# Residual rows straight into the residual buffer, weights and constants by other transfers, half of the squares on ScalarE

## The edit

Four things are changed, and the tables of the planner with them.

1. The rows for the residual sum are loaded into `xh` (a step `xres`, issued some steps after the store of the rows that lay there, and waiting for that store), and the sum is formed in place. `xr` serves the norm only.
2. Each weight row of 4096 elements is read as four parts of 1024, which lie 16 elements apart in DRAM.
3. Fourteen small constants come as two packed transfers; the large mask `c_cmask` has a semaphore of its own, waited for at the first scores.
4. The square of every second relu tile is done by ScalarE, the others stay with GpSimd.

The planner no longer holds the output projection back for the `xr` buffers, does not begin a norm sequence in the middle of another, and has other numbers in PATIENCE and in all of COURSE.

```diff
+                if st[0] == "store" and st[1] + 1 < NT:
+                    rows_due.append(((st[1] + 1, st[2]), RES_LATER))
...
-                    if n >= 1:
-                        u = xnum[n, "r", t]
-                        dve.wait_ge(*tok["xr", u])
-                        dve.wait_ge(*tok["stored", n - 1, t])
-                    else:
+                    dve.wait_ge(*tok["xh", n, t])
+                    if n == 0:
...
-                        add = xr[u % 2][:, cs_] if n >= 1 else xh[:, t, cs_]
-                        dve.tensor_tensor(xh[:, t, cs_], add, bank[b], ALU.add).then_inc(*up("dve_res"))
+                        dve.tensor_tensor(xh[:, t, cs_], xh[:, t, cs_], bank[b], ALU.add).then_inc(*up("dve_res"))
...
+                elif kind == "xres":
+                    _, n, t = st
+                    r0 = n % NCH * CH + t * 128
+                    sp.wait_ge(*tok["stored", n - 1, t])
+                    sp.dma_start(xh[:, t, :], x_d[n // NCH, r0:r0 + 128, :]).then_inc(*up(f"xh_in{t}", 16))
...
-                    pool.dma_start(slot, wt_d[cache_row[kind] - 1]).then_inc(*up(name, 16))
+                    pool.dma_start(slot.rearrange("p (a n) -> p a n", a=PARTS),
+                                   wt_d[cache_row[kind] - 1, :, :, 0:4096 // PARTS]).then_inc(*up(name, 16))
...
-                    for dst, key in ((ident, "c_ident"), (rt, "c_rt"), (onesb, "c_ones"), (ones4, "c_ones4"),
-                                     (selbias, "c_selbias")):
-                        pool.dma_start(dst, cd[key]).then_inc(*up("ident_in", 16))
+                    pool.dma_start(packa, packa_d).then_inc(*up("ident_in", 16))
...
+                    pool.dma_start(packb, packb_d).then_inc(*up("const_sw", 16))
+                    tok["const", 0] = at("const_sw")
                     load(2)
                     pool.dma_start(QT[64:96, :, :], cd["c_cmask"].unsqueeze(1).broadcast_to([32, 12, CH])
-                                   ).then_inc(*up("const_sw", 16))
-                    tok["const", 0] = at("const_sw")
+                                   ).then_inc(*up("cmask_in", 16))
...
+                    if fs % 2:
+                        p, i = fc // 2, fc % 2 * 4 + fs
+                        if i <= 1 and "actT_read" in tok:
+                            act.wait_ge(*tok["actT_read"])
+                        act.wait_ge(*tok["relu", n, fc, fs])
+                        act.activation(actT[:, i, :], relu_t[fs % 2], AF.Square).then_inc(*up("act_up"))
+                        tok["actT", n, p, i] = tok["relu_read", fs % 2] = at("act_up")
...
-                elif kind == "up":
+                elif kind == "up" and st[3] % 2 == 0:
...
-        if (st[0] == "wout" or st[0] == "ln" and st[2] == "x") and st[1] >= 1 and len(xuses) >= 2 and xuses[-2] not in past:
+        if st[0] == "ln" and st[3] == 0 and norms[-1][3] < 3:
+            return False
+        if st[0] == "ln" and st[2] == "x" and st[1] >= 1 and len(xuses) >= 2 and xuses[-2] not in past:
             return False
```

More of the change, by code:

```diff
@@ L93, in _consts @@
     return c
+LOADED = ("c_cos", "c_sin", "c_cmask", "c_E", "c_dmatp", "c_zeta8", "c_xi", "c_gam")
 TASKS = ("kc", "kA", "kB", "q0A", "q0B", "q1A", "q1B", "rqA", "rqB", "rkA", "rkB")
@@ L104 @@
 NSLOT = 5
+RES_LATER = 6
+PARTS = 4
+GAP = 16
+PACKB = 1700
 RING = {"S": (0, 3), "P": (3, 2), "F": (5, 3)}
@@ L531, in step @@
                 b, done = self.dense(1.71, self.get("feat", n, "m", t), self.get("w", (f"O{nh}", n)))
-                done = self.run("dve", 0.72, done, self.get("xr", self.x) if n >= 1 else 0.0)
+                done = self.run("dve", 0.72, done, self.get("xh", t))
                 self.put(done, *b)
             self.put(done, "res", n, t)
-            if n >= 1:
-                self.put(done + 5.0, "xr", self.x + 2)
-                self.x += 1
         elif kind == "up":
@@ L543, in step @@
             self.put(done, *b)
-            done = self.run("pool", 1.1, done)
+            done = self.run("act", 0.6) if fs % 2 else self.run("pool", 1.1, done)
             self.put(done, "relu", fs % 2)
@@ L550, in step @@
             self.put(done, *b)
+            if st[2] == 3 and st[4] == 1:
+                self.put(done + 9.0, "xh", st[3])
 SPAN = 215.0
-PATIENCE = (19.8, 46.2, 36.1, 79.7, 17.3, 24.3, 35.4, 1666.8)
+PATIENCE = (22.8, 76.2, 74.7, 142.2, 20.6, 24.5, 29.0, 11164.2)
 COURSE = {
     "a": (
[4 rows of a table removed]
[4 rows of a table added]
     ),
     "r": (
[4 rows of a table removed]
[4 rows of a table added]
     ),
     "f": (
[4 rows of a table removed]
[4 rows of a table added]
     ),
     "x": (
[4 rows of a table removed]
[4 rows of a table added]
     ),
     "j": (
[4 rows of a table removed]
[4 rows of a table added]
     ),
     "c": (
[4 rows of a table removed]
[4 rows of a table added]
     ),
     "e": (
[4 rows of a table removed]
[4 rows of a table added]
     ),
@@ L641, in emit @@
             xuses.append(("lnr",) + st[1:])
-        if st[0] == "wout" and st[1] >= 1:
-            xuses.append(st)
         clocks.keep()
@@ L691, in build @@
     x_d = din("x", [NB, S, D])
[L692 to L695, removed]
+    wb_d = din("w_b", [128, PARTS, 2240 // PARTS + GAP])
+    wt_d = din("w_tiles", [25, 128, PARTS, 4096 // PARTS + GAP])
+    packa_d = din("packa", [128, 512])
+    packb_d = din("packb", [128, PACKB])
     lnw1_d = din("ln1_t", [128, 8])
@@ L698, in build @@
     qkw_d = din("qkw_t", [128, 5])
-    pek_d = din("pek_t", [128, 16])
-    pev_d = din("pev_t", [128, 16])
     retw_d = din("retw", [1, 512])
-    cd = {k: din(k, v.shape) for k, v in consts.items() if not k.startswith("_")}
+    cd = {k: din(k, v.shape) for k, v in consts.items() if k in LOADED}
     out_d = nc.dram_tensor("out", [NB, S, D], F32, kind="ExternalOutput").ap()
@@ L712, in sb @@
             return es.enter_context(nc.sbuf_tensor("sb_" + name, list(shape), dt))[:]
[L714 to L717, removed]
+        packa = sb("packa", [128, 512], BF16)
+        ident, rt, onesb, ones4 = (packa[:, 128 * i:128 * i + 128] for i in range(4))
         cos = sb("cos", [128, CH], F32)
         sin = sb("sin", [128, CH], F32)
[L720 to L723, removed]
+        packb = sb("packb", [128, PACKB], BF16)
+        tri = packb[:, 0:256].rearrange("p (a q) -> p a q", a=2)
+        ovl = packb[:, 256:384].rearrange("p (c j) -> p c j", c=4)
+        cvalid = packb[:, 384:388]
+        pek = packb[:, 388:404]
+        pev = packb[:, 404:420]
+        wk2 = packb[:, 420:548].rearrange("p (a d) -> p a d", a=2)
+        wv2 = packb[:, 548:676].rearrange("p (a d) -> p a d", a=2)
+        selbias = packb[:, 676:1188].rearrange("p (t j) -> p t j", t=16)
+        chot = packb[:, 1188:1700].rearrange("p (c j) -> p c j", c=4)
         vcmpT = chot[0:64, 0:2, :]
-        selbias = sb("selbias", [128, 16, 32], BF16)
         dmatp = sb("dmatp", [128, 4, 128], F32)
@@ L732, in build @@
         qkw = sb("qkw", [128, 5], F32)
-        pek = sb("pek", [128, 16], BF16)
-        pev = sb("pev", [128, 16], BF16)
         retw = sb("retw", [128, 512], F32)
-        wk2 = sb("wk2", [128, 2, 64], BF16)
-        wv2 = sb("wv2", [128, 2, 64], BF16)
         epsb = sb("epsb", [128, 1], F32)
@@ L805, in build @@
         bankh = [b.bitcast(BF16) for b in bank]
-        names = ["const_in", "const_sw", "dve_init", "xr_in0", "xr_in1", "xh_in0", "xh_in1", "xh_in2", "xh_in3", "cs_in", "e_in0", "e_in1",
+        names = ["const_in", "const_sw", "cmask_in", "dve_init", "xr_in0", "xr_in1", "xh_in0", "xh_in1", "xh_in2", "xh_in3", "cs_in", "e_in0", "e_in1",
                  "x_out0", "x_out1", "x_out2", "x_out3", "mv_k0", "mv_k1", "mv_q00", "mv_q01", "mv_q10", "mv_q11",
@@ L869, in stored_at @@
             return 1 if kind in PROJ_KEYS else 0
-        xuse = [st[1:] if st[0] == "ln" else st[1:2] + ("r",) + st[2:]
-                for st in plan if ((st[0] == "ln" and st[2] == "x") or st[0] == "wout") and st[1] >= 1]
+        xuse = [st[1:] for st in plan if st[0] == "ln" and st[2] == "x" and st[1] >= 1]
         xnum = {u: i for i, u in enumerate(xuse)}
@@ L876, in order @@
         def order():
+            rows_due = []
             for st in plan:
+                if rows_due and rows_due[0][1] <= 0:
+                    yield ("xres",) + rows_due.pop(0)[0]
+                rows_due = [(row, left - 1) for row, left in rows_due]
                 yield st
-                use = st[1:] if st[0] == "lnr" and st[2] == "x" else (st[1], "r", st[2]) if st[0] == "wout" else None
-                if st[0] == "init":
+                if st[0] == "store" and st[1] + 1 < NT:
+                    rows_due.append(((st[1] + 1, st[2]), RES_LATER))
+                use = st[1:] if st[0] == "lnr" and st[2] == "x" else None
+                if st[0] == "init2":
                     yield ("xl", 0)
@@ L1042, in pe_program @@
                     if stage == "c" and r == 0:
+                        if n == 0:
```

(57 more changed lines are left out.)

## The computation

```python
xn = rms_norm(h, ln1_w)
proj = xn @ w_in                       # 2840 columns: q, three k/v pairs, gates, retention q, k, v, gate
o_nsa = nsa_mixer(...)                 # compressed, selected and sliding-window attention, gated
o_ret = retention_mixer(...)           # 4 heads, chunkwise with a decayed state
mix = jnp.concatenate([o_nsa, o_ret], axis=-1)
h = h + mix @ w_out                    # the residual rows are x itself
hn = rms_norm(h, ln2_w)
h = h + jnp.square(jax.nn.relu(hn @ w_up)) @ w_down
```

## Where the time went without the edit

| | before |
|---|---|
| time, median of 3 | 1979.98 us (1975.65 to 1981.73) |
| the profiled execution: its own time | 1975.25 us |
| the profiled execution: span of its slowest core | 1973.9 us |
| TensorE busy | 1797.2 us (91%) |
| VectorE busy | 1102.0 us (56%) |
| ScalarE busy | 1003.3 us (51%) |
| GpSimd busy | 433.0 us (22%) |
| loads of weights from float32 (GpSimd's queue) | 32 of 1 MB (as bf16) |
| loads of rows into `xr` | 56 of 512 KB |

### Profiler output for the unedited kernel

The page is one execution under the profiler, slowest core; times in us unless marked ns, Lnnn a source line. Parts: engine busy times, 40 slices in busy tenths (PEclk is TensorE's granted clock), DMA queues, the critical chain, the costliest instruction groups (busy, mean ns, idle before and its releaser), DMA issues.

```text
span 1973.6 us, 44785 instructions; the slowest of 8 cores (1963.1 to 1973.9 us)
## 1 busy us (share of the span) xinstructions
PE 1797.2 (91%) x13696; PEld 966.1 (49%) x13696; DVE 1102.0 (56%) x2585; ACT 1003.3 (51%) x2065; POOL 433.0 (22%) x421
## 2 busy tenths in 40 slices
PE   3656879998999999999999999999999999999799
PEld 2234435544554555555544455555645555554344
DVE  5457656756666456563666568565656544532222
ACT  3345545565554748557553455546554755552311
POOL 2020042033011420122222311214011320221122
PEclk9779999999999999999999999999999999999899
DMA  9776497877744544334363465434443334224442
GB/s 182 148 192 140 110 197 204 234 169 187 238 150 152 180 153 144 137 118 158 133 218 133 172 201 207 135 124 155 162 164 125 134 108 172 88 109 142 155 144 91
DMA packets 69329, 308.89 MB, mean 157 GB/s; under 512 B 13648, under 2 KB 25072, under 8 KB 40304
## 3 DMA queue, kind: packets, MB, share of 16 engines
q1 hardware_dynamic: 60864, 269.95, 40.4%
q0 software_dynamic: 8240, 36.09, 11.0%
HBM read 288.03 MB, written 43.57 MB: 168 GB/s over the span
## 4 chain that ended last, share of the span: by engine, by line
PE 69%; DVE 11%; DMA 8%; issue 6%; ACT 3%; POOL 1%; SPq 1%; DVEq 1%; ACTq 0%; POOLq 0%
PE pb L1207 19%; PE pb L1191 19%; PE pb L1054 6%; PE pb L1174 5%; PE pb L924 5%; PE pb L1094 4%; PE pb L983 4%; DMA sb_WS<-w_tiles 2%; DMA sb_xr<-x 2%; PE pb L906 2%; DMA sb_rqx<-sb_turned 1%; DMA sb_QT<-sb_turned 1%; PE pb L1062 1%; DMA sb_WS<-wcache 1%; DMA wcache<-sb_WS 1%
## 5 line engine op out<-in xcount | busy, mean ns | idle before, releaser
L1371 ACT ACTIVATE sb_PT<-pb 128x512 bf16<-128x512 f32 (+2 forms) x832 | 433.1, 581 | 235.9 <-PE pb L1094 151.6
L1191 PE MATMUL pb<-sb_T8h,sb_WS 128*128 128x512 bf16 x2048 | 470.9, 380 | 6.0 <-DVE sb_T8h L1472 3.8
L1207 PE MATMUL pb<-sb_WS,sb_actT 128*128 128x512 bf16 x2048 | 465.8, 380 | 2.8 <-POOL sb_actT L1856 2.8
L1856 POOL TENSOR_TENSOR sb_actT<-sb_relu_t 128x512 bf16<-128x512 f32 x256 | 278.2, 1090 | 813.1 <-ACT sb_relu_t L1405 810.7
L1772 DVE TENSOR_TENSOR sb_xh<-sb_xh,pb 128x512 f32<-128x512 f32 x256 | 174.7, 686 | 315.0 <-PE pb L1207 314.0
L1207 PEld LDWEIGHTS pb<-sb_WS,sb_actT 128*128 128x128 bf16 x2048 | 195.5, 98 | 224.2 <-issue 8.1
L1191 PEld LDWEIGHTS pb<-sb_T8h,sb_WS 128*128 128x128 bf16 x2048 | 194.9, 98 | 223.2 <-issue 12.0
L1405 ACT ACTIVATE sb_relu_t<-pb 128x512 f32<-128x512 f32 x256 | 152.8, 600 | 261.7 <-PE pb L1191 256.3
L1054 PE MATMUL pb<-sb_QT,sb_ksT 128*128 128x512 bf16 (+3 forms) x640 | 199.8, 348 | 2.6 <-ACT sb_QT L1380 2.1
L924 PE MATMUL pb<-sb_T8x,sb_WS 128*128 128x512 bf16 x704 | 175.6, 396 | 7.9 <-DMA sb_WS<-w_tiles 3.2
L1094 PEld LDWEIGHTS pb<-sb_vs_aug,sb_PT 128*128 128x128 bf16 x2176 | 126.4, 97 | 94.8 <-issue 27.1
(11 more groups left out here) (187 smaller groups left out, 2401.9 us busy)
## 6 DMA issues: line engine op xcount, KB each, us to landing
sb_WS<-wcache SPq DMA_DIRECT2D x168, 1024.0 KB, 5.8
sb_WS<-w_tiles POOLq DMA_DIRECT2D x32, 1024.0 KB, 15.2
sb_xr<-x SPq DMA_DIRECT2D x56, 512.0 KB, 5.0
wcache<-sb_WS SPq DMA_DIRECT2D x25, 1024.0 KB, 11.8
out<-sb_xh SPq DMA_DIRECT2D x32, 512.0 KB, 4.5
sb_QT<-sb_turned SPq DMA_DIRECT2D x128, 32.0 KB, 4.8
sb_WS<-wcache SPq DMA_DIRECT2D x6, 560.0 KB, 5.8
sb_xh<-x SPq DMA_DIRECT2D x4, 512.0 KB, 8.0
```

Source lines behind the costliest of these rows:

```text
L1191: mm = pe.matmul(bank[b], w[:, kc, fs * 128:(fs + 1) * 128], T8["h"][:, kc, :], start=kc == 0, stop=kc == 7, skip_group_check=True)
L1207: mm = pe.matmul(bank[b], actT[:, i, t * 128:(t + 1) * 128], w[:, i, :], start=i == 0, stop=i == 7, skip_group_check=True)
L1371: act.activation(PT[slot][:, lo:hi], bank[b][:, lo:hi], AF.Exp, scale=0.125).then_inc(*up("act_exp"))
L1856: pool.tensor_tensor(actT[:, i, :], relu_t[fs % 2], relu_t[fs % 2], ALU.mult).then_inc(*up("pool_up"))
```

## Measured

The edit saved 1.3% of the run time.

The kernel after took 1953.16 us (median of 4), the one before 1977.82 us (median of 4 beside it); the ratio is 0.9867 (0.984 to 0.9895), so it is faster by 26 us.

What follows compares the result with a forecast made beforehand. The prediction took TensorE to bound the kernel and summed 1980 - 8 (start) - 12 (middle) + 4 (squares) = 1964 us, 8 times in 10 between 1935 and 1986 us.

Steps and rivals of the forecast that it cites:

- 8 us gained at the start: At the start, three waits of TensorE are touched; 8 of the 15 us were counted as gained.
- 12 us in the middle: In the middle, transposes wait 39.1 us in 22 times for normalized rows; a third, 12 us, should go.
- 4 us lost to the squares: In ScalarE's order, squares stand between exponentials that attention needs; 4 us charged, little gained from relieving GpSimd.
- the bytes are the same and the DMA engines are nearly full, so parts of rows change little: At the start, the 6.1 us wait for weights may shrink or not when weight rows are cut in parts.
- a gain at the first transpose and the compression: At the start, packing cuts some 4 of 15.5 us before the first transpose; the compression's 5.5 us mask wait goes.
- The ceiling for the middle: From 1000 to 1750 us TensorE is busy 718.6 of 750 us; outside the start about 4% can be gained.

## Looking back

### Why the prediction was right in direction, near in size, and wrong in its reasons

The forecast was 1964 us; the kernel took 1953 us, 0.9867 of before. It summed 8 us gained at the start, 12 us in the middle and 4 us lost to the squares. That it came this near is luck in part: the runs found some 16 us at the start from the transfers alone, nothing of the 12 us where they were expected, and a gain from the squares instead of a loss.

The main cause of the measured outcome is that the weight loads were cut into four parts per row. That edit alone on the kernel before gave 0.993 (14 us), and with the packed constants 0.9917 (16 us); the kernel after with the old transfers kept only 0.9952, so the transfers are worth 17 us of its 26 us. On top of the transfers, order and residual rows gave 5 us (0.9892, with all squares on GpSimd) and the squares on ScalarE 5 us more; the intervals of these steps overlap, the single executions do not.

- The step that failed: "the bytes are the same and the DMA engines are nearly full, so parts of rows change little". Bytes and load times of the weights did stay (26.3 us a load before, 28.0 us with parts), and TensorE's wait for weights, which the forecast looked at, did not shrink with parts alone (6.1 us before, 8.7 us). But the small transfers between projection and attention share the engines with them: four moves of 32 KB landed in 12.8 us beside whole rows and in 5.8 us beside parts, TensorE's wait for the move of the query rows went from 8.1 to 1.9 us, and its first up matmul came at 258.7 instead of 269.7 us (median of the cores). The mean packet of GpSimd's queue, which loads the weights, fell from 0.46 to 0.185 us with the parts, both times beside packed constants. In the Trainium skill, "DMA: Bandwidth & Descriptors", section "Queues, rings and completion order", a DMA engine takes turns between queues and finishes a packet of one before it switches. The trace agrees as far as it goes: shorter packets on one queue, shorter landings on the other. The turns themselves are not in the trace, and no run shows that the packets which the profile counts are the packets of that rule. Nor were the size of the parts and their new distance in DRAM tried apart.
- Packed constants and the mask were given a gain at the first transpose and the compression. Both waits did shrink: the first transpose started at 12.6 instead of 15.5 us and the mask's 5.5 us went. Yet these edits alone made the kernel slower, 1.0082 (16 us): with whole rows, weights issued earlier held up another queue's constants, which landed after 45.1 instead of 19.6 us, and TensorE stood still for 18.1 us. With the parts beside them the same edits cost nothing. The two edits are not additive: their separate effects, -14 and +16 us, would give +2 us, and together they gave -16 us.
- The middle was to give 12 us through shorter waits for normalized rows, as the norm got its buffers for itself. This failed too. From 300 us on these waits grew, from 17.9 to 22.9 us on the slowest core and on each of the others, and a new wait of 15.5 us came up: for the residual sum, which now waits for the new load of residual rows (43.5 us of VectorE's time). With all squares on GpSimd, what follows the first up matmul took as long as before (1701.0 against 1700.2 us, medians of the cores), so order and residual rows gained nothing there. What the new order did give lies at the start, beside the new transfers: the first up matmul came at 246.8 us instead of 254.8 us. And the residual rows need it: with all other edits and the old order the kernel was slower than before, 1.0036. One cause is seen: the store that a residual load waits for held up a load of weights issued behind it, and TensorE waited 10.7 us, against 3.2 us where only the transfers are new; the rest of that loss is not traced. Order, residual rows and squares together were worth 9.5 us (0.9952 with the old transfers), near the 8 us that the forecast's 12 and 4 leave, but not for the reason given.
- The squares on ScalarE were charged 4 us, and the charge had the wrong sign. With all of them on GpSimd the kernel took 0.9892 of before, with half on ScalarE 0.9867; the median over the cores was 1947 to 1953 us and 1940 to 1941 us. They gain about 5 us on the slowest core.
- The ceiling for the middle, about 4% of idle time, was read a little high. That core's trace lacks 98 matmul records between 1000 and 1750 us; the six cores that have them all were busy 724 to 727 of the 750 us, not 718.6. No term rested on it.

What stays open: why the squares gain, as TensorE's waits for squared tiles explain only 3.0 us; and what the residual rows cost or give by themselves, as no run has them without either the new order or the squares.

### What to carry to other kernels

Where big loads of one queue fill the DMA engines, ask how long the small transfers of other queues take to land, and who waits for them: cutting the rows of the big loads can help though their bytes and own times stay. Making a big load start earlier can cost more than the wait it removes (here +16 us) if something small and urgent on another queue falls behind it. A load that must wait for a store should not stand ahead of loads that others need soon in the same engine's order (here 10.7 us in one event).

### What the runs showed of the hardware that was not expected

With the same weights and the same order, four 32 KB moves landed in 12.8 to 14.8 us beside weight loads with whole rows and in 5.8 to 6.5 us beside rows in four parts; other moves of that size gained less or nothing. A single 256 KB load took 45.1 us to land behind five whole-row weight loads issued just before it, and 21.3 us behind the same loads in parts.
